# Linear attention of the first block: a level's scores one place later, its masked copies and the outputs two places later

### Which function is being tuned?

```python
def hgrn2(q, f_logit, inp, gate, lb, valid):
    log_f = jnp.logaddexp(jnp.log(jnp.maximum(lbh, LB_FLOOR)), jnp.log1p(-lbh) + jax.nn.log_sigmoid(f_logit))
    k = (1.0 - lbh) * jax.nn.sigmoid(-f_logit)
    def step(state, xs):
        cb = jnp.cumsum(lfc, axis=1)
        rel = cb[:, :, None] - cb[:, None, :]
        dec = jnp.where(causal, jnp.exp(jnp.where(causal, rel, 0.0)), 0.0)
        a = jnp.einsum('bqhd,bkhd,bqkhd->bhqk', qc, kc, dec)
        o = jnp.einsum('bhqk,bkhe->bqhe', a, vc) + ...
    o = _rms(from_chunks(o)) * jax.nn.silu(gate)
```

### What was edited?

Scores move from place 4 of a level to place 5, masked copies and `far` from 5 to 7, and the outputs' list starts two places later, which makes the list of places 100 long where it was 98. The rate at which places are dealt out rises from 0.78 to 0.8. `gaps`, `exps` and `decayed` stay at places 0, 1 and 2.

```diff
-    HG_OUT = [43 + 6 * hd for hd in range(4)] + [83 + 3 * hd for hd in range(4)]
+    HG_OUT = [45 + 6 * hd for hd in range(4)] + [85 + 3 * hd for hd in range(4)]
     HG_STEPS = HG_OUT[7] + 6
...
-            x = hg_at_step(u, 5)
+            x = hg_at_step(u, 7)
             if x and x[2] in HG_TILES:
                 masked(*x)
...
-            x = hg_at_step(u, 5)
+            x = hg_at_step(u, 7)
             if x and x[2] in (7, 8):
                 far(*x)
...
         for u in range(HG_STEPS):
-            x = hg_at_step(u, 4)
+            x = hg_at_step(u, 5)
             if x:
                 scores(*x)
...
-            w_in("dq", "rope", bg, 0.78, dst=DQ, rope=("p2", "c2", "s2", 0.125))
+            w_in("dq", "rope", bg, 0.8, dst=DQ, rope=("p2", "c2", "s2", 0.125))
```

More of the change, by code:

```diff
@@ L3617, in walk @@
             bg = E.bg("hgrn", li)
-            w_in("dq", "rope", bg, 0.78, dst=DQ, rope=("p2", "c2", "s2", 0.125))
[L3619 to L3622, removed]
+            w_in("dq", "rope", bg, 0.8, dst=DQ, rope=("p2", "c2", "s2", 0.125))
+            w_in("dk", "rope", bg, 0.8, dst=DK, rope=("p2", "c2", "s2", 1.0))
+            w_in("dv", "tm", bg, 0.8, dst=DV, toks=TOK, tiles=8)
+            w_in("rq", "rope", bg, 0.8, dst=RQ, rope=("p1", "c1", "s1", 1.0))
+            w_in("rk", "rope", bg, 0.8, dst=RK, rope=("p1", "c1", "s1", 1.0))
             drain(bg)
```

### What did one profiled run look like?

The page is one execution under the profiler, slowest core; times in us unless marked ns, Lnnn a source line. Parts: engine busy times, 40 slices in busy tenths (PEclk is TensorE's granted clock), DMA queues, the critical chain, the costliest instruction groups (busy, mean ns, idle before and its releaser), DMA issues.

```text
span 2743.8 us, 49227 instructions
## 1 busy us (share of the span) xinstructions
PE 2569.7 (94%) x19196; PEld 2384.6 (87%) x19196; DVE 1468.5 (54%) x2672; ACT 1348.5 (49%) x2339; POOL 1985.1 (72%) x2181
## 2 busy tenths in 40 slices
PE   6889999998999999999998999978989998998999
PEld 6889888898999888889898998677879998778999
DVE  5876432358736874333458744645355436764540
ACT  4434444555654534445455645551255445564543
POOL 6966556797989966558798988250059999566997
PEclk8999999999999999999999999998999999999999
DMA  6433334444655433334455775120026665333665
GB/s 199 132 88 100 108 101 125 126 144 137 186 172 157 139 93 101 108 108 133 118 166 147 212 199 136 42 86 7 1 72 191 185 185 154 90 92 109 187 187 154
DMA packets 682934, 354.90 MB, mean 129 GB/s; under 512 B 11121, under 2 KB 680913, under 8 KB 682321
## 3 DMA queue, kind: packets, MB, share of 16 engines
q1 hardware_dynamic: 680464, 343.45, 43.6%
q10 hardware_dynamic: 2240, 8.31, 0.9%
HBM read 350.67 MB, written 1.05 MB: 128 GB/s over the span
## 4 chain that ended last, share of the span: by engine, by line
PE 71%; DVE 11%; POOL 8%; ACT 4%; issue 3%; DMA 2%; ACTq 0%; DVEq 0%
PE pb L276 70%; POOL wl L345 8%; ACT pool L299 1%; DVE bx L655 1%; ACT wh L334 1%; DVE xl L784 1%; DMA raw<-in_w_in 1%; DVE pool L1078 1%; PE pb L553 0%; DVE bx L790 0%; DMA raw<-in_w_ffn_in 0%; DVE bx L3265 0%; DMA raw<-in_ffn_w 0%; DVE pool L952 0%; PE pb L1309 0%
## 5 line engine op out<-in xcount | busy, mean ns | idle before, releaser
L345 POOL TENSOR_TENSOR wl<-raw,wh 128x256 fp32r<-128x256 f32 (+1 forms) x2164 | 1973.9, 948 | 748.8 <-ACT wh L334 747.5
L276 PE MATMUL pb<-xh,wh 128*128 128x272 f32 (+2 forms) x3104 | 940.9, 303 | 26.2 <-DVE pool L494 5.1
L334 ACT ACTIVATE wh<-raw 128x1024 fp32r<-128x1024 f32 (+2 forms) x669 | 689.7, 1033 | 451.6 <-PE pb L276 310.0
L276 PE MATMUL pb<-xh,wl 128*128 128x272 f32 (+2 forms) x3104 | 891.0, 287 | 0.0
L276 PE MATMUL pb<-xl,wh 128*128 128x272 f32 (+2 forms) x3104 | 891.0, 287 | 0.0
L276 PEld LDWEIGHTS pb<-xh,wh 128*128 128x128 f32 x3104 | 592.7, 191 | 52.5 <-issue 19.2
L276 PEld LDWEIGHTS pb<-xl,wh 128*128 128x128 f32 x3104 | 593.2, 191 | 3.3
L276 PEld LDWEIGHTS pb<-xh,wl 128*128 128x128 f32 x3104 | 592.2, 191 | 0.0
L276 PE MATMUL pb<-pool 128*128 128x128 f32 (+15 forms) x2064 | 325.5, 305 | 38.0 <-DVE pool L1078 14.6
L276 PEld LDWEIGHTS pb<-pool 128*128 128x128 f32 (+6 forms) x2064 | 237.6, 176 | 104.2 <-DVE pool L1078 19.8
L276 PE MATMUL pb<-u2h,wh 128*128 128x256 f32 x840 | 242.3, 288 | 5.5 <-DVE u2l L647 5.0
(11 more groups left out here) (374 smaller groups left out, 3826.7 us busy)
## 6 DMA issues: line engine op xcount, KB each, us to landing
raw<-in_w_in SPq DMA_DIRECT2D x208, 512.0 KB, 3.7
raw<-in_ffn_w SPq DMA_DIRECT2D x120, 512.0 KB, 3.8
raw<-in_w_ffn_in SPq DMA_DIRECT2D x88, 512.0 KB, 3.8
raw<-in_w_branch SPq DMA_DIRECT2D x48, 512.0 KB, 3.6
raw<-in_od_w_in SPq DMA_DIRECT2D x41, 512.0 KB, 3.8
raw<-in_w_ffn_out SPq DMA_DIRECT2D x32, 512.0 KB, 3.8
raw<-in_ev_w_in SPq DMA_DIRECT2D x20, 512.0 KB, 3.9
raw<-in_w_out SPq DMA_DIRECT2D x16, 512.0 KB, 3.6
```

The source lines that it names most:

```text
L276: return e.matmul(out, lhsT=l, rhs=r, start=a, stop=z, skip_group_check=True)
L334: E.e.activation(hi, src, ACT.Copy).then_inc(*sig("weight_hi", ("hi", g)))
L345: E.e.tensor_tensor(lo[:, s, :], src[:, s, :], hi[:, s, :].bitcast(F32), SUB).then_inc(*sig("weight_lo", *[("lo", g, i) for i in ks]))
```

### How long did it take before?

| what | value |
| --- | --- |
| median of 3 runs | 2747.8 us (2744.36 to 2748.49) |
| the profiled execution's own time | 2745.64 us |
| its span | 2743.8 us |
| TensorE matmuls busy | 2569.7 us (94%) |
| VectorE busy | 1468.5 us (54%) |
| ScalarE busy | 1348.5 us (49%) |
| GpSimd busy | 1985.1 us (72%) |
| chain that ended last | PE 71%, DVE 11%, POOL 8%, ACT 4% |

### What did the forecast say?

VectorE was taken to set the pace beside dq and dk; 12 us lost, partly absorbed by shrinking waits, and perhaps a third of 14.6 us regained gave net about +7 us: 2755 us, range 2742 to 2766.

### Faster or slower?

New time over old: 0.9973, so close to no change.

The changed kernel took 2742.28 us (median of 16 runs, 2733.57 to 2751.63), the kernel before 2750.46 us (16 runs, 2743.71 to 2760.21). The ratio is 0.9973 with a 95% interval of 0.996 to 0.9985: faster by 0.27%, or about 7.4 us.

The account below looks back on a forecast made before the run.

Parts of the forecast that it names:

- the rate 0.8: Background places beside dq to rk: the rate only keeps the longer list of steps ending at the same piece.
- 12 us for the masked copy: VectorE beside dq and dk: without a masked copy before `decayed`, about five levels per layer lose 1.2 us waiting for the exponential.
- VectorE waited less for TensorE at the rotary steps: Waits of VectorE for TensorE, 1.58 us before one rotary step, shrink or absorb some of the 12 us loss.
- 7.6 us for a level of VectorE's work: VectorE stream from first `decayed` of level 0 to that of level 6: (179.43 - 126.30) / 7 = 7.6 us a level.
- The distance of two places between release and scores: Scores also need the masked copy, now behind `decayed`; the distance stays at two places, so half the hoped-for win is gone.
- third of 14.6 us coming back: TensorE's waits for `decayed` over both layers: perhaps a third of the 14.6 us comes back.
- The outputs two places later: Linear attention's outputs: two places later they lie where TensorE is full, and cost nothing.
- The prediction's rival, most of the 14.6 us coming back: Rotary copies and late levels cover the exponential, the extra place removes most `decayed` waits: about 2736 us; chance of faster 0.2.

### Why was the prediction wrong?

It forecast 2755 us (range 2742 to 2766), slower by 7 us. The kernel took 2742.28 us, at the lower end of that range, and was faster by 0.27% (ratio 0.9973, interval 0.996 to 0.9985), where slower was forecast. The main cause is that the new rate moves the background work of later stages, which the diff does not name.

**The main cause was missed: a rate is not only a pace.** The prediction said that the rate 0.8 "only keeps the longer list of steps ending at the same piece". That step failed. The fraction of a place that is left when the linear attention's list runs out is carried into the stages behind it: 0.92 at the rate 0.78, 0.48 at 0.8. With nothing but that fraction set to 0.48, the kernel before took 0.9977 of its time (interval 0.9964 to 0.999), and with nothing but the rate changed 0.9977 as well (0.9961 to 0.9993). The whole change, measured again beside the first of these, took 0.9978. From the gate projection rg to the end of the second branch projection the two layers together took 190.2 us in two traces and 191.7 us in a third with the old fraction and 185.6 us in all five traces with the new one. Of that, 3.8 us were two waits of TensorE for the square of a retention head. ScalarE had that head behind the rounding of the linear attention's output, for which it waited 4.74 us and worked 2.12 us; with the new fraction the head comes first. With the fraction changed only from rg on, the same stretches shortened by as much; the time took a ratio of 0.9987, whose interval reaches 1.0. The stretches show 4.6 us of the 7.4 us; where the rest lies is not shown.

**VectorE does wait for the exponential, but the price was put too high.** The prediction took 12 us for the masked copy no longer standing between the differences and the decayed operands, at 1.2 us in five levels of each layer. The waits came, 26.0 us where there were 2.2 us, but most of them lie where VectorE has time. Beside dq and dk, from the first decayed operands of level 0 to those of level 6, they were 4.6 us in each layer: four levels of 1.13 to 1.18 us, where the prediction had five of 1.2. In layer 2 this stretch of VectorE took 43.9 us before and 43.7, 45.5 and 45.6 us in three traces with the new places: between 0.2 us less and 1.7 us more, where the prediction had 6 us more. Two things stand against the waits. VectorE waited less for TensorE at the rotary steps, 1.8 to 3.3 us for 4.2 us, as the prediction had allowed for. And it was busy for 37.2 to 37.6 us instead of 39.7 us; 1.4 us of that is no saving, since at the faster rate the stretch holds the rotary steps of seven pieces and no longer of eight. So the masked copy's part is smaller than 6 us a layer, and its exact size is not shown. The prediction's 7.6 us for a level of VectorE's work stands; its second end belongs to level 7 and not, as the prediction said, to level 6.

**The distance of two places between release and scores was read rightly.** The prediction said that the scores would now wait for the masked copy, which follows `decayed`, so that the distance does not grow. The waits for the decayed operands, 14.6 us, went, but 7.1 us of waits for the masked copy took their place. The prediction's third of 14.6 us coming back has no shorter wait to show for it, since the outputs brought waits too.

**The outputs two places later were not free of waits.** The prediction had them where TensorE is full. The first head's scaling (L1108) now falls on a place where VectorE does `decayed` ahead of it, and TensorE waits for the scaling before the next head's values: 7.1 us in four waits. The place is not the whole reason: with the rate alone, and the outputs at their old places, TensorE waits 4.7 us for the scaling. In sum TensorE waits 14.2 us in this stage's exchanges where it waited 14.6 us.

**What the places are worth was not isolated.** With the new places and the new rate between dq and rk, but the old fraction restored behind them, the ratio was 0.9988 with an interval of 0.9977 to 1.0. With the rate alone it was 0.9977, as with the whole change, so on top of the rate the places show no gain. In layer 2 dq to rk took 176.1 us in four traces with the old places and rate, 181.5 us with the rate alone, and 177.3 to 178.9 us in three traces with rate and places: in these traces the rate made the stage longer, and the places took part of it back. In layer 1 the stage took 174.9 to 184.8 us for one and the same kernel. A VectorE step ahead of the changed code took 10.7 us in one trace and 1.0 us in the other, and TensorE waited 7.9 us behind the long one. Of the traces with the long step the changed kernel's has 184.8 us, the three at the old places and rate 182.3 to 183.9 us. So in the traces the stage grew by some 1 to 3 us a layer, in the direction that was forecast; in the run times with the old fraction restored no loss shows, as their interval ends at 1.0.

The prediction's rival, most of the 14.6 us coming back, which would give 2736 us, had the right sign by luck: the waits for the decayed operands went, but others took their place, and the gain came from elsewhere.

### What carries over to other kernels?

Where work is interleaved by a running credit, a change of a rate can also shift every later stage up to the next reset; set the credit by hand at the stage's end to see the two effects apart, and try its values on purpose. Judge a change of some us by stages and by two traces of each kernel: here one pair of traces showed the changed stage 2.5 us longer, where a second pair showed it 7.7 us shorter, because one VectorE step ahead of the changed code took 10.7 to 11.4 us in three of the four and 1.0 us in the last. Look for such a step before a difference is explained. A new wait of an engine is not a price until the length of the whole stretch is read: other waits can shrink. Count the work inside the stretch too, since a changed pace moves work out of it.

### What did the runs show of the hardware that was not expected?

TensorE's clock falls behind its waits in this stage, the new one for the output's scaling among them. Windows of layer 2, kernel before and then the changed kernel's second trace:

```profile
999.00:1009.00 10.00, 8.94 (x75) 8.04 (x74) 6.79 (x11) 3.20 (x5) 4.24 (x4) 1.00 0.25 69
```

```profile
999.00:1009.00 10.00, 9.89 (x66) 9.22 (x67) 5.84 (x12) 3.66 (x6) 3.04 (x5) 0.83 0.18 52
```

The granted clock is 0.83 of full speed over these 10 us for 1.00, so part of them ran at 1.2 GHz, right behind a wait of 2.90 us. The three pieces around it together took 21.4 to 22.9 us in the three traces with the changed places, and 19.8 us before; with the rate alone, where the clock falls too, 25.2 us. In the eight traces each of TensorE's twelve longest waits between dq and rk, 2.9 to 7.9 us, was followed by a fall. So were some shorter ones: behind one and the same wait of 1.80 us for L1078 the clock fell in one trace and stayed at 1.00 in another. The Trainium skill (TensorE: Matmul & The Clock Gate, HAM oscillation) tells of such a fall where matmuls wait for their data inside a loop; the trace agrees, with 0.83 behind 2.90 us.

VectorE's steps with two SBUF inputs do not have one length. In the first trace of before those of `gaps` and `decayed` with 128x512 elements take 0.68 us in the mean where GpSimd is idle meanwhile (11 of them, one for nine tenths of its time), and 0.92 us where it works for at least nine tenths of the time (45). The Trainium skill (GPSIMD Engine Reference, Specifications) has GpSimd's SBUF interfaces shared with VectorE, with contention for VectorE instructions with two SBUF inputs; the trace agrees, 0.92 against 0.68 us. Whether this has a part in VectorE being busy for less time beside dq and dk was not tested by a run of its own.

One VectorE step can take ten times its usual time. L952, with two SBUF inputs, took 10.69 us in the kernel before and 1.04 us in the changed kernel's second trace, with the same instructions ahead of it on every engine. In the long case GpSimd worked meanwhile without a pause:

```profile
103.47 17.10 POOL L345 TENSOR_TENSOR wl<-raw,wh 128x256 fp32r<-128x256 f32 x24
```

GpSimd had no pause in the short case either, so its work alone does not settle it; why the step is held in one execution and not in the next stays open.
